# Two fp32 blocks on one core: gate rows as turns, VectorE's pauses, the last outputs, the first half slab

## What was changed

`gate_row` turns the broadcast column with a transpose where it multiplied it by `ident`. At the start the first half slab is loaded by two transfers of its own ahead of `x`, with a signal of its own, and ScalarE and VectorE split it ahead of the first pieces of `x`. In `ple(0)` VectorE updates tile 1 ahead of its last two pieces of tile 0. In the attention stage VectorE waits for each of GpSimd's two scales ahead of a split, and at the last MLP's start it scales tile 1 ahead of a split. At the end it updates tile 1's first half ahead of tile 0's gain, waits for each scale with nothing else to do, multiplies gain and scale in one operation for the second halves, and the four quarters are stored in another order.

```diff
@@ -336,12 +336,20 @@
         @block.sync
         def _(sp):
             sp.dma_start(const[:, 0:C_TRI], T["const_tab"][:, 0:C_TRI]).then_inc(S("ident_in"), 16)
+
+            def first_quarter(k0, u):
+                w = T["ffn1_w_in"][0].rearrange("(k p) (u n) -> p k u n", p=P, u=2)
+                to = raw[:, 0, :].rearrange("p (k u n) -> p k u n", k=4, u=2)
+                return sp.dma_start(to[:, k0:k0 + 2, u, :], w[:, k0:k0 + 2, u, 0:256])
+
+            for u in range(2):
+                first_quarter(0, u).then_inc(S("raw_half"), 16)
             sp.dma_start(h_lat[:, 0], T["x"][0, 0:P]).then_inc(S("x_in0"), 16)
 
             def first_tables():
                 sp.dma_start(const[:, C_TRI:C_END], T["const_tab"][:, C_TRI:C_END]).then_inc(S("const_in"), 16)
                 sp.dma_start(pos_i[:], T["positions"][0].rearrange("(m p) -> p m", p=P),
-                             allow_slow_non_contiguous=True).then_inc(S("pos_in"), 16)
+                             allow_slow_non_contiguous=True).then_inc(S("const_in"), 16)
 
             def first_rows():
                 for o in range(2):
@@ -373,7 +381,12 @@
             def ffn(run, epilogues):
                 l, which = run // 2, run % 2 + 1
                 wo = T[f"ffn{which}_w_out"][l]
-                load(ffn_up(l, which, 0, 0))
+                if run == 0:
+                    ring.take()
+                    for u in range(2):
+                        first_quarter(2, u).then_inc(S("raw0"), 16)
+                else:
+                    load(ffn_up(l, which, 0, 0))
                 load(ffn_up(l, which, 1, 0))
                 if run == 0:
                     sp.dma_start(h_lat[:, 1], T["x"][0, P:2 * P]).then_inc(S("x_in1"), 16)
@@ -459,11 +472,11 @@
                 load(wide(T["attn_w_o_2"][0], 2 * j))
             mlp(1)
 
-            for m in range(MT):
-                for half, sig in ((0, "out_ready"), (1, "out_ready1")):
-                    c = slice(512 * half, 512 * half + 512)
-                    sp.wait_ge(S(sig), m + 1)
-                    sp.dma_start(out[0, m * P:(m + 1) * P, c], out_t[:, m, c]).then_inc(S("stored"), 16)
+            for m, half, sig, count in ((0, 0, "out_ready", 1), (1, 0, "out_ready", 2),
+                                        (1, 1, "out_ready1", 1), (0, 1, "out_ready1", 2)):
+                c = slice(512 * half, 512 * half + 512)
+                sp.wait_ge(S(sig), count)
+                sp.dma_start(out[0, m * P:(m + 1) * P, c], out_t[:, m, c]).then_inc(S("stored"), 16)
             sp.wait_ge(S("stored"), 64)
 
 
@@ -652,7 +665,7 @@
                 for half in halves:
                     for k in range(4):
                         g = ada_of(l, part, v)[:, 4 * half + k:4 * half + k + 1].to_broadcast([P, P])
-                        last = pe.matmul(ps[:, b0 + half, k * P:(k + 1) * P], g, ident, start=True, stop=True)
+                        last = turn(ps[:, b0 + half, k * P:(k + 1) * P], g)
                     last.then_inc(S("gate_ps"), 1)
 
             def pool_turn(src, g, b):
@@ -875,7 +888,7 @@
 
             def sums():
 
-                pe.wait_ge(S("const_in"), 16)
+                pe.wait_ge(S("const_in"), 32)
                 pe.wait_ge(S("e_logf"), 1)
                 pe.wait_ge(S("e_ms"), 3)
                 for i, c in enumerate((C_TRI, C_SUF)):
@@ -1690,10 +1703,11 @@
             act.wait_ge(S("zeros_set"), 1)
             act.activation(junk[:, 0:1], zeros[:, 0:1], ACT.Silu)
             (s0, u0), (s1, u1) = ring.take(), ring.take()
+            c = slice(0, 1024)
+            act.wait_ge(S("raw_half"), 32)
+            act.activation(w_hi[:, s0, c], raw[:, s0, c], ACT.Copy).then_inc(S(f"hi{s0}"), 1)
             act.wait_ge(S("vec_set"), 1)
-            x_high(0, 0, 2, gain_of(0, 0), True)
-            split_half(s0, u0, 0)
-            x_high(0, 2, 4, gain_of(0, 0), True)
+            x_high(0, 0, 4, gain_of(0, 0), True)
             split_half(s0, u0, 1)
             split_half(s1, u1, 0)
             x_high(0, 4, 6, gain_of(0, 0), True)
@@ -2153,11 +2167,13 @@
                     i = 2 * m + half
                     c = slice(512 * half, 512 * half + 512)
                     act.wait_ge(S("h_upd"), 4 * 11 + i + 1)
+                    if m:
+                        act.wait_ge(S("a_sq"), 4 + half + 1)
                     act.activation(junk[:, c], h_lat[:, m, c], ACT.Square, scale=1.0 / 32,
                                    accum_out=ssq_h[:, i:i + 1]).then_inc(S("a_sq"), 1)
             for m in range(MT):
                 act.wait_ge(S("rstd_h"), 9 + m + 1)
-                act.wait_ge(S("scaled"), 2 + 2 * m + 1)
+                act.wait_ge(S("scaled"), 2 + m + 1)
                 act.activation(out_t[:, m, 0:512], f_t[:, m, 0:512], ACT.Copy,
                                scale=rstd_h[:, m:m + 1]).then_inc(S("out_ready"), 1)
 
@@ -2444,9 +2460,8 @@
             vector_columns((0,))
             dve.wait_ge(S("vec_set"), 1)
             (s0, u0), (s1, u1) = ring.take(), ring.take()
-            x_low(0, 0, 2, gain_of(0, 0), True)
             split_half(s0, u0, 0)
-            x_low(0, 2, 4, gain_of(0, 0), True)
+            x_low(0, 0, 4, gain_of(0, 0), True)
             split_half(s0, u0, 1)
             split_half(s1, u1, 0)
             x_low(0, 4, 6, gain_of(0, 0), True)
@@ -2529,7 +2544,7 @@
             dve.tensor_copy(kT, cut(bank(2), 2, SEQ)).then_inc(S("e_Td"), 1)
             part(1)
             whole()
-            dve.wait_ge(S("const_in"), 16)
+            dve.wait_ge(S("const_in"), 32)
             mask_wide(0)
             dve.wait_ge(S("e_sc"), 2)
             for o in range(2):
@@ -2666,8 +2681,8 @@
                 split((1,))
                 x_low(0, 4, 6, scale)
                 z_product(1)
+                tile_update(1, "z_used", done)
                 x_low(0, 6, KT, scale)
-                tile_update(1, "z_used", done)
                 n["epi"] += 1
                 n["sq"] += 1
                 x_low(1, 0, KT, scale)
@@ -2927,7 +2942,9 @@
                 TT(cut(OA[b // 2][:, (b % 2) * 512:(b % 2) * 512 + 512], 4, P), cut(bank(4 * (b % 2)), 4, P),
                    ard[:, c].unsqueeze(2).to_broadcast([P, 4, P]), ALU.mult).then_inc(S("a_oa"), 1)
 
-            split()
+            dve.wait_ge(S("rstd"), 2 * n["sq"] + 1)
+            split()
+            dve.wait_ge(S("rstd"), 2 * n["sq"] + 2)
             split()
             xn_tile1(h_lat, xn_l)
             evict(0, YCK[:, 1], 3)
@@ -2992,8 +3009,8 @@
             gated_add(1, h_lat, table, 10, "h_upd", 3)
             x2_split()
             x2_split()
+            scaled_tile(1)
             split((1,))
-            scaled_tile(1)
             n["sq"] += 1
             x2_split()
             x2_split()
@@ -3004,20 +3021,33 @@
             mlp(no_job, b0=0, last=True)
             dve.wait_ge(S("final_g_in"), 16)
             dve.wait_ge(S("gate_set"), 12)
-            for m in range(MT):
-                for half in range(2):
-                    c = slice(512 * half, 512 * half + 512)
-                    t = cut(tmp[:], 2, MT, 512)[:, half, m]
-                    dve.wait_ge(S("acc0"), n["epi"] + 1 + m * (half + 1))
-                    step(TT(t, bank(2 * m + half), gain[:, c], ALU.mult))
-                    TT(h_lat[:, m, c], h_lat[:, m, c], t, ALU.add).then_inc(S("h_upd"), 1)
-                    dve.wait_ge(S("h_upd"), 4 * 11 + 2 * m + half + 1)
-                    TT(f_t[:, m, c], h_lat[:, m, c], final_g[:, c], ALU.mult).then_inc(S("scaled"), 1)
-                r = rstd_h[:, m:m + 1]
-                dve.wait_ge(S("rstd_h"), 9 + m + 1)
-                dve.wait_ge(S("scaled"), 2 + 2 * m + 2)
-                dve.tensor_scalar(out_t[:, m, 512:1024], f_t[:, m, 512:1024], r, None,
-                                  ALU.mult).then_inc(S("out_ready1"), 1)
+
+            def last_update(m, half):
+                c = slice(512 * half, 512 * half + 512)
+                t = cut(tmp[:], 2, MT, 512)[:, half, m]
+                dve.wait_ge(S("acc0"), n["epi"] + 1 + m * (half + 1))
+                step(TT(t, bank(2 * m + half), gain[:, c], ALU.mult))
+                TT(h_lat[:, m, c], h_lat[:, m, c], t, ALU.add).then_inc(S("h_upd"), 1)
+
+            def last_gain(m):
+                dve.wait_ge(S("h_upd"), 4 * 11 + 2 * m + 1)
+                TT(f_t[:, m, 0:512], h_lat[:, m, 0:512], final_g[:, 0:512], ALU.mult).then_inc(S("scaled"), 1)
+
+            def last_out(m):
+                dve.wait_ge(S("h_upd"), 4 * 11 + 2 * m + 2)
+                dve.scalar_tensor_tensor(out_t[:, m, 512:1024], h_lat[:, m, 512:1024], rstd_h[:, m:m + 1],
+                                         final_g[:, 512:1024], ALU.mult, ALU.mult).then_inc(S("out_ready1"), 1)
+
+            for half in range(2):
+                last_update(0, half)
+            last_update(1, 0)
+            last_gain(0)
+            dve.wait_ge(S("rstd_h"), 9 + 1)
+            last_update(1, 1)
+            last_gain(1)
```

(6 more changed lines are left out.)

## The computation

```python
for i in range(DEPTH):                       # DEPTH = 2; kind 0: pooling, kind 1: attention
    sh1, sc1, g1, sh2, sc2, g2 = jnp.split(s_lat @ ada_w[i] + ada_b[i], 6, axis=-1)
    a_l = modulate(rms_norm(h_lat, norm_g[i, 0]), sh1, sc1)
    ...
    h_lat = h_lat + g1[:, None, :] * y_l
    m_l = modulate(rms_norm(h_lat, norm_g[i, 1]), sh2, sc2)
    h_lat = h_lat + g2[:, None, :] * sq_relu_mlp(m_l, mlp_w1[i], mlp_w2[i])
    ...
return rms_norm(h_lat, final_g)
```

## The kernel as it stood

| | |
|---|---|
| time, median of 3 runs | 1880.2 us |
| the profiled execution's own time | 1879.73 us |
| its span in the trace | 1877.9 us |
| TensorE (PE) busy | 1856.1 us, 99% |
| VectorE (DVE) busy | 1351.0 us, 72% |
| ScalarE (ACT) busy | 952.4 us, 51% |
| GpSimd (POOL) busy | 125.5 us, 7% |
| chain that ended last | PE 92%, DVE 4%, ACT 2% |
| mean granted TensorE clock | 0.998 |

### Its profile

How to read it: one execution, slowest core, us unless ns; L and a number is a source line. 1 busy time by engine, 2 the same in 40 slices (tenths; PEclk the granted TensorE clock), 3 DMA queues, 4 the chain that set the end, 5 groups by cost and what they waited for, 6 DMA issues and landing times.

```text
span 1877.9 us, 24511 instructions
## 1 busy us (share of the span) xinstructions
PE 1856.1 (99%) x9658; PEld 1562.5 (83%) x9658; DVE 1351.0 (72%) x1622; ACT 952.4 (51%) x1416; POOL 125.5 (7%) x177
## 2 busy tenths in 40 slices
PE   9999999999999999999999999999999999999997
PEld 6888888888878887877888888999899987889996
DVE  7888866977878887845589897775575557766554
ACT  6444564544464445535464446553554456645443
POOL 0230002000010000000010000000200002000000
PEclk9999999999999999999999999999999999999999
DMA  9787544877568774654586764554465546226552
GB/s 321 267 283 266 163 140 137 287 254 266 188 220 281 255 256 160 216 163 164 169 307 222 272 224 157 192 179 160 158 201 181 191 146 202 90 91 212 180 193 76
DMA packets 198626, 379.70 MB, mean 202 GB/s; under 512 B 13065, under 2 KB 104721, under 8 KB 198513
## 3 DMA queue, kind: packets, MB, share of 16 engines
q1 hardware_dynamic: 195968, 370.28, 57.9%
q0 software_dynamic: 2208, 7.73, 1.3%
q10 hardware_dynamic: 336, 0.14, 0.0%
HBM read 377.06 MB, written 1.05 MB: 201 GB/s over the span
## 4 chain that ended last, share of the span: by engine, by line
PE 92%; DVE 4%; ACT 2%; issue 1%; POOL 1%; DMA 0%; SPq 0%; POOLq 0%; ACTq 0%; DVEq 0%
PE ps L478 23%; PE ps L480 23%; PE ps L479 23%; PE ps L1201 4%; PE ps L1204 4%; PE ps L1203 4%; PE ps L488 4%; DVE w_lo L2181 1%; PE ps L673 1%; PE ps L623 1%; PE ps L1322 1%; PE ps L1346 1%; DVE h_lat L2229 1%; DVE xt_lo L2198 1%; PE ps L655 0%
## 5 line engine op out<-in xcount | busy, mean ns | idle before, releaser
L2181 DVE TENSOR_TENSOR w_lo<-raw,w_hi 128x1024 fp32r<-128x1024 f32 x602 | 716.2, 1224 | 167.1 <-ACT w_hi L1473 164.2
L1473 ACT ACTIVATE w_hi<-raw 128x1024 fp32r<-128x1024 f32 x602 | 614.2, 1056 | 245.1 <-PE ps L480 186.5
L478 PE MATMUL ps<-w_hi,xt_hi 128*128 128x512 f32 x1280 | 507.1, 396 | 2.9 <-DVE w_lo L2181 2.1
L480 PE MATMUL ps<-w_hi,xt_lo 128*128 128x512 f32 x1280 | 497.5, 389 | 0.0
L479 PE MATMUL ps<-w_lo,xt_hi 128*128 128x512 f32 x1280 | 496.5, 388 | 0.0
L478 PE MATMUL ps<-w_hi,ht_hi 128*128 128x512 f32 x784 | 309.9, 395 | 0.0
L480 PE MATMUL ps<-w_hi,ht_lo 128*128 128x512 f32 x784 | 305.6, 390 | 0.0
L479 PE MATMUL ps<-w_lo,ht_hi 128*128 128x512 f32 x784 | 305.4, 389 | 0.0
L478 PEld LDWEIGHTS ps<-w_hi,xt_hi 128*128 128x128 f32 x1280 | 240.5, 188 | 55.4 <-DVE w_lo L2181 4.3
L480 PEld LDWEIGHTS ps<-w_hi,xt_lo 128*128 128x128 f32 x1280 | 240.3, 188 | 50.6
L479 PEld LDWEIGHTS ps<-w_lo,xt_hi 128*128 128x128 f32 x1280 | 240.8, 188 | 47.6 <-issue 1.2
(11 more groups left out here) (280 smaller groups left out, 1354.0 us busy)
## 6 DMA issues: line engine op xcount, KB each, us to landing
raw<-mlp_w_dram SPq DMA_DIRECT2D x192, 512.0 KB, 4.3
raw<-ffn_w_in_dram SPq DMA_DIRECT2D x176, 512.0 KB, 5.5
arena<-ada_w_dram SPq DMA_DIRECT2D x96, 512.0 KB, 6.1
raw<-ffn_w_out_dram SPq DMA_DIRECT2D x88, 512.0 KB, 4.4
raw<-odd_w_in_dram SPq DMA_DIRECT2D x48, 512.0 KB, 4.8
raw<-attn_w_qkv_dram SPq DMA_DIRECT2D x24, 512.0 KB, 4.9
raw<-even_w_in_dram SPq DMA_DIRECT2D x22, 512.0 KB, 4.7
raw<-ple_w_gate_dram SPq DMA_DIRECT2D x16, 512.0 KB, 4.2
```

What stands on the lines that cost most here:

```text
L478: pe.matmul(dst, a_hi, hi, start=start, stop=False)
L480: return pe.matmul(dst, a_lo, hi, start=False, stop=stop)
L1473: act.activation(w_hi[:, slot, c], raw[:, slot, c], ACT.Copy).then_inc(S(f"hi{slot}"), 1)
L2181: TT(w_lo[:, slot, c], raw[:, slot, c], w_hi[:, slot, c].bitcast(F32), ALU.subtract).then_inc(S(f"lo{slot}"), 1)
```

## A guess before measuring

TensorE, busy for 99% of the span, was taken to bound the kernel. Gate rows 4.0, last MLP 0.9, attention 0.3 and end 1.5 sum to 6.7 us less: 1873.5 us, 8 times in 10 between 1870.5 and 1877.0.

## Measured

Change in run time: -0.43%.

The changed kernel takes 1871.93 us (median of 6 runs, 1871.74 to 1872.29), against 1880.18 us before (6 runs). The ratio is 0.9957, with a 95% interval of 0.9944 to 0.997: 8.2 us less. The span of the profiled execution falls from 1877.9 to 1870.1 us.

A forecast was written before the change was run, and what follows sets the result against it.

The forecast's parts named there:

- Gate rows: Five rows' worth between products, made by one-pass turns, save 0.88 us each: 4.4 us, of which 4.0 counted.
- The discount for waits behind the rows: Of 4.4 us from rows between products only 4.0 counted, as TensorE may merely wait sooner.
- The row at the last MLP's start: 8 of the 48 gate blocks, where TensorE would only wait sooner for the pieces of x: no gain counted.
- The pauses of VectorE in the attention stage: Two waits in the attention stage, worth perhaps 0.3 us.
- The last MLP's start: Scaling ahead of the split gives back 0.9 us of TensorE's 1.27 us idle before the turn of tile 1.
- The end: From TensorE's last matmul to last output: about 4.9 us in place of 6.4, so 1.5 us less.
- The start: First product earlier, but second slab split only when its transfer lands, with the same bytes ahead: nothing counted.

## Looking back

### Why the prediction was right

Forecast were 1873.5 us, in a range of 1870.5 to 1877.0; measured were 1871.93. The main cause of the gain is the one that was put first: gate rows made with half the matmuls, on an engine that is busy for 99% of the span. With that one line changed and nothing else the kernel took 1875.75 us, 4.7 of the 8.2 us. The terms, one by one:

- Gate rows, 4.4 us worked out and 4.0 counted. Each whole row between products gave 0.88 to 0.93 us, and with the two half rows it was 4.56 us in all. The discount for waits behind the rows was not needed: nothing behind them took the time back. The row at the last MLP's start gave nothing, as was said: the first product there starts 5.34 us earlier (1680.42 for 1685.76), no more than the 5.30 us that the kernel had gained ahead of it. "Perfetto Trace Analysis" of the Trainium skill, section "Transposes", asks that a logical transpose be a transpose and no standard matmul; the trace agrees, with 1.04 us for 8 blocks in place of 1.95.

- The pauses of VectorE in the attention stage, two waits for GpSimd's scales, were counted as 0.3 us and gave 2.0. This is the term of the sum that was mis-sized, and the step that failed: the prediction read the collision of GpSimd with VectorE off the last MLP, where it costs GpSimd 0.9 us, and gave the attention stage a guess, without looking at its rows. There GpSimd's first 128x1 operation stood in the trace with 5.72 us, since VectorE had four splits to run one behind the other and the operation got through only at their end. With the two waits taken out of the changed kernel it grew from 1.18 back to 5.72 us, and the time rose from 1871.93 to 1874.33 us. With only the gate rows changed it took 5.72 us too, and the stage gained nothing. "SBUF — State Buffer" of the Trainium skill, section "SBUF: two separate sides", tells of a pair of ports that VectorE, in operations with two SBUF inputs, and GpSimd take as an exclusive lock for a whole instruction. The trace agrees that GpSimd waits and is not merely slowed: its operation ends 0.05 us behind VectorE's last split. But the wait lasted through six instructions of VectorE and not one. That the lock is what holds it is the Trainium skill's account; the runs here show the wait and that it ends with VectorE's work.

- The last MLP's start, counted as 0.9 us: 0.9 measured. With VectorE pausing, GpSimd's power took 0.56 us in place of 1.42, and TensorE's idle time fell from 1.27 to 0.42 us. Not all of it need be this edit's: with only the gate rows changed 0.5 us came at the same place, as GpSimd's power happened to begin ahead of VectorE's split, and no run has this edit alone.

- The end, counted as 1.5 us: 1.6 measured. In all six traces the stretch from the last matmul's end to the last output keeps to two values: 6.4 us in the two that have the old order, 4.8 us in the four that have the new one.

- The start, counted as nothing. This step missed: in the profiled execution the changed kernel is 1.0 us later there. The argument was that the second slab sets the pace and lands when it did, since the bytes ahead of it are the same. The first half holds: in the trace of before and in the three traces with the new start the thirteenth product begins 2.72 or 2.73 us behind the slab's first rounding. The second half does not: that rounding starts at 12.56 us in the changed kernel, at 11.84 with its two waits in the attention stage taken out, and at 11.68 with the transfer of x put first, against 11.28 to 11.53 in the three traces with the old start; the turn of tile 1 is later than before by as much, 1.02, 0.31 and 0.15 us. Between 5 and 8 us the DMA moved 315 to 350 GB/s with the new start and 360 to 364 with the old one. Why it moved less, and why the three differ so, stays open. Nor did the first product come earlier in the changed kernel's trace (11.29 us for 10.90), as forecast; with the two waits taken out, and the same start, it did (10.10).

  The old start does not keep its time either: with only the gate rows changed, and with the old start put back into the changed kernel, the turn of tile 1 was 0.6 to 0.7 us later than in the kernel before, with the slab on time, where TensorE's clock was granted at 0.50 and 0.62 of full from 11 to 14 us. The timed runs say that the kernel with the old start is 0.9 us faster (1871.05 against 1871.93 us), but the two come from different sets of runs, so that 0.9 us is no more than a sign.

- Not spoken of in the forecast: in `ple(0)`, the first gated embedding, VectorE's update of tile 1 ahead of the last pieces of tile 0 made the next product 0.2 us later in all four traces that have it, and not in the one that has not.

The sum came out 1.6 us too high: 1.7 short on the attention stage, 0.6 short on the gate rows, about 0.1 on the end, against 1.0 and 0.2 lost at the start and in `ple(0)`, make 1.2; the medians differ by 0.4 us more than the spans of the two profiled executions. That gains and losses which the sum did not have partly cancel is luck.

### What to carry to other kernels

Where TensorE fills the span, count its matmul records, not its calls: an fp32 product with an identity that shows two records for a block is a transpose at twice the price, and its cost comes off the end wherever a product follows it directly. Before pricing a pause of VectorE, look up GpSimd's small operations in that very stage: one that shows microseconds where it shows 0.2 elsewhere may be waiting for VectorE's train of work to end, and if somebody waits for the scale, a pause gives back part of that: here the operation became 4.5 us shorter, and TensorE gained 2.0. Lay two traces on each other by the products that both run in the same order; the jumps of their distance price the edits without a run, except where two of them meet at one place and at the start, which differs from one execution to the next.

### What the runs showed of the hardware

GpSimd can be kept out for much longer than one VectorE operation. In the three traces without waits in the attention stage its TENSOR_SCALAR of 128x1, begun while VectorE ran a TENSOR_TENSOR with both inputs in SBUF, took 5.72 us and got no turn between the five such operations that followed directly. That is no rule for all of GpSimd's operations. Its power, a TENSOR_TENSOR, began in the kernel before under the first of two splits that followed each other directly, and ended at 1187.27 us, in the middle of the second:

```profile
1185.64 2.36 DVE L2181 TENSOR_TENSOR w_lo<-raw,w_hi 128x1024 fp32r<-128x1024 f32 x2 [0.89 <-ACT w_hi L1473]
...
1185.79 1.48 POOL L3040 TENSOR_TENSOR rstd<-rstd,minus_half 128x1 f32<-128x1 f32 x1
```

And at 317.03 us, beside two VectorE products that read PSUM, the power took its usual 0.55 us. Why these differ is open.

The start of one program is not the same in each execution. These two stretches are of starts with the same instructions; the columns are the stretch, its length, the busy times of PE, PEld, DVE, ACT and POOL with their instructions, the granted clock, the DMA share and GB/s. First the kernel before, then the one with only the gate rows changed:

```profile
11.00:14.00 3.00, 3.00 (x12) 2.00 (x12) 2.88 (x5) 2.52 (x5) 0.00 (x0) 1.00 1.05 359
```

```profile
11.00:14.00 3.00, 3.00 (x8) 2.33 (x8) 2.87 (x5) 2.56 (x5) 0.00 (x0) 0.50 1.06 358
```

TensorE was granted the upper of its two levels (2.4 GHz) in the first and the lower (1.2 GHz) in the second, and ran 12 products in the one and 8 in the other. Ahead of its first product it had sat idle for 1.70 us in the first and 3.39 in the second:

```profile
10.71 0.69 PE L478 MATMUL ps<-w_hi,xt_hi 128*128 128x512 f32 x1 [3.39 <-DVE w_lo L2181]
```

The eight turns and four products of zeros ahead of that idle time had taken 3.67 us in the first and 1.96 in the second, though the rows give both a granted clock of 1.00 from 5 to 8 us: there the column does not tell the engine's speed. The second start lost 0.6 us against the first, as much as many an edit at a start would bring.
